# Attention kernel on one core: the value quads one to a head, the fade multiplied by ScalarE in late tiles, tile 1's rows squared earlier

## The edit

Three parts.

1. **Quads.** The quad s = 6 of a tile moves to the next tile, behind the scores of the second piece in head 0 (in tile 15 it stays where it was). Quads 0, 2 and 4 go to the second half of heads 1, 2 and 3, in every tile alike (in tile 15 quad 4 goes ahead of head 3). `stage_p` moves to head 1. In opening tiles `a_max_spread` moves ahead of the late piece, `a_subtract` ahead of the row maxima, the wait for the new query behind `norm_a`, `a_sum` behind the last half of the projection. GpSimd's order follows.
2. **Fade.** ScalarE multiplies the first piece of the first map by `fade`, in place, in one instruction behind the one that makes the factor. VectorE's `join` of that piece waits for it and needs one instruction per bank instead of two.
3. **Start.** `square_a(2)` goes ahead of the gates' wait, behind the tanh of the decode rows; `chain_x(1)` goes ahead of the decode rows' gate on VectorE.

```diff
@@ filler (TensorE)
+                    if opens:
+                        a_max_spread(g)
-                elif (h, half) == (0, 1):
-                    if opens:
-                        a_max_spread(g)
-                    else:
-                        if len(cuts(t)) == 2:
-                            k_transposes(j)
-                        else:
-                            value_quad(t, 0, g)
+                elif (h, half) == (0, 1):
+                    if not opens and len(cuts(t)) == 2:
+                        k_transposes(j)
+                    if t:
+                        value_quad(t - 1, 6, (t - 1) // 4)
...
-                            value_quad(t, 0, g)
-                    else:
-                        value_quad(t, 2, g)
+                    value_quad(t, 0, g)
...
-                    value_quad(t, 2 if opens else 4, g)
+                    value_quad(t, 2, g)
                 elif (h, half) == (3, 0):
+                    if t == NT - 1:
+                        value_quad(t, 4, g)
                     project_a(j, 3, 0)
-                    if opens:
-                        value_quad(t, 4, g)
                 else:
                     q_transposes(j)
+                    project_a(j, 3, 1)
                     if opens:
                         a_sum(g)
-                    project_a(j, 3, 1)
+                    if t < NT - 1:
+                        value_quad(t, 4, g)
@@ main loop (TensorE)
-                            if h == 0 and t % 4:
-                                value_quad(t, 0, t // 4)
...
-                        value_quad(t, 6, t // 4)
+                        if t == NT - 1:
+                            value_quad(t, 6, t // 4)
@@ fades (ScalarE)
                 act.activation(fade[:, h % 2, :], dm[:, h % 2, :], ACT.Exp).then_inc(fade_done, 1)
+                act.wait_ge(fade_done, FADE[t, h] + 1)
+                first = Pr[:, PLACE[t, h, 0][0], 0:cuts(t)[0][1]]
+                act.activation(first, first, ACT.Copy, scale=fade[:, h % 2, 0:1]).then_inc(faded, 1)
@@ join (VectorE)
+                    ve.wait_ge(faded, FADE[t, h] + 1)
                     for o, n in banks(t, c):
                         a1, a2 = p1[:, o:o + n], p2[:, o:o + n]
-                        link(ve.tensor_scalar(a2, a2, w4[:, 2:3], None, ALU.mult))
-                        ve.scalar_tensor_tensor(out=a1, in0=a1, scalar=fade[:, h % 2, 0:1], in1=a2,
+                        ve.scalar_tensor_tensor(out=a1, in0=a2, scalar=w4[:, 2:3], in1=a1,
                                                 op0=ALU.mult, op1=ALU.add).then_inc(a_done, 1)
@@ start (ScalarE, then VectorE)
             act.activation(zX[0:TR, :], tmpD[0:TR, :], ACT.Tanh, scale=0.5).then_inc(thX, 1)
+            square_a(2)
...
             act.wait_ge(gx_st, 16)
-            square_a(2)
...
+            chain_x(1)
             ve.wait_ge(thX, 1)
...
-            chain_x(1)
             scale_x(1)
@@ tile loop (VectorE), two pieces
+                        if h == 0 and opens:
+                            a_subtract(g)
                         row_max(t, h, 1)
...
-                            new_query(g)
-                            a_subtract(g)
@@ tile loop (GpSimd)
-                value_pages(t, 0)
                 if t == NT - 1:
                     next_weights(3)
                 if t + 1 < NT:
                     x_store(t + 1)
                     pool.wait_ge(pj_free, pj.done((1, t + 1)))
                     k_store(t + 1)
                 if t == NT - 2:
                     next_weights(1)
+                value_pages(t, 0)
...
-                if t % 4:
-                    value_pages(t, 4)
+                value_pages(t, 4)
                 if t + 1 < NT:
                     pool.wait_ge(pj_free, pj.done((2, t + 1)))
                     v_store(t + 1)
-                if t % 4 == 0:
-                    value_pages(t, 4)
                 value_pages(t, 6)
```

More of the change, by code:

```diff
@@ L321, in build @@
         first_full = sem("first_full"); first_ev = sem("first_ev"); first_g = sem("first_g"); thX = sem("thX"); gx_made = sem("gx_made"); gx_st = sem("gx_st"); gx_in = sem("gx_in"); hg_in = sem("hg_in")
-        s_full = sem("s_full"); m_done = sem("m_done"); p_done = sem("p_done"); fade_in = sem("fade_in"); fade_done = sem("fade_done")
+        s_full = sem("s_full"); m_done = sem("m_done"); p_done = sem("p_done"); fade_in = sem("fade_in"); fade_done = sem("fade_done"); faded = sem("faded")
         a_done = sem("a_done"); pv_done = sem("pv_done"); sq_done = sem("sq_done"); normed = sem("normed")
@@ L1082, in filler_b @@
                     a_exponent(t // 4)
-                    stage_p(t, t // 4)
                 elif h == 0 and len(cuts(t)) == 2 and j < NT:
@@ L1148, in _ @@
             for t in range(NT):
-                if t % 4:
-                    stage_p(t, t // 4)
                 for h in range(H):
                     after_h = (t, h + 1, 0) if h + 1 < H else (t + 1, 0, 0) if t + 1 < NT else None
+                    if h == 1:
+                        stage_p(t, t // 4)
                     filler_a(t, h)
@@ L1592, in _ @@
                                 a_weights(g)
-                        elif h == 0 and opens:
-                            new_query(g)
-                            a_subtract(g)
-                        else:
+                        elif not (h == 0 and opens):
                             key_products(t, s, g)
@@ L1605, in _ @@
                         elif h == 0 and opens:
+                            new_query(g)
                             key_slot(t, s, g)
```

## The computation

```
s = einsum('bqhcd,bkhcd->bhcqk', qi, kf) * Dh ** -0.5       # two score maps per head, c = 0, 1
p = softmax(where(k_pos <= q_pos, s, -inf), axis=-1)
a = p[:, :, 0] - lam * p[:, :, 1]
o = einsum('bhqk,bkhv->bqhv', a, vf)                         # 4 heads, 128 value columns each
y = rms_norm(o, subln_w) * (1 - lam_init) * silu(gate)
```

## Baseline

| | before |
|---|---|
| median of 3 runs | 2117.64 us (2114.46 to 2125.52) |
| profiled execution | 2115.08 us, of which the span is 2113.5 |
| TensorE matmul busy | 1931.5 us (91%) |
| VectorE busy | 1610.6 us (76%) |
| ScalarE busy | 522.1 us (25%) |
| GpSimd busy | 232.1 us (11%) |
| phase A, from the span's start to the first matmul of phase B | 1074.6 us |

### Its profile

One profiled execution on the slowest core, in us unless ns is written; L12 is line 12 of the kernel. 1 busy time (PEld: TensorE's weight loads), 2 busy tenths in 40 slices (PEclk: granted clock), 3 DMA queues, 4 the chain that ended last, 5 costly groups with the idle time before them and its releaser, 6 DMA issues.

```text
span 2113.5 us, 31697 instructions
## 1 busy us (share of the span) xinstructions
PE 1931.5 (91%) x9642; PEld 1193.9 (56%) x9642; DVE 1610.6 (76%) x3464; ACT 522.1 (25%) x1290; POOL 232.1 (11%) x448
## 2 busy tenths in 40 slices
PE   7899999988998988987787999999999999999887
PEld 4445445544444454544465777677667777677543
DVE  3688767776777787877758888888889887988853
ACT  2233323333333433433320111111111111111110
POOL 1000122211111111111040000000000000000030
PEclk9999999999899999998898999999999999999978
DMA  6354566644344334355365565555555555555573
GB/s 236 120 165 159 162 199 207 195 142 141 130 150 155 119 115 160 118 191 214 100 205 170 174 194 181 173 185 180 170 190 174 176 183 175 182 187 186 162 240 123
DMA packets 166687, 358.69 MB, mean 170 GB/s; under 512 B 21188, under 2 KB 26068, under 8 KB 166528
## 3 DMA queue, kind: packets, MB, share of 16 engines
q1 hardware_dynamic: 132112, 241.46, 35.3%
q0 software_dynamic: 34416, 115.29, 16.6%
HBM read 324.62 MB, written 32.05 MB: 169 GB/s over the span
## 4 chain that ended last, share of the span: by engine, by line
PE 39%; DVE 9%; ACT 2%; issue 1%; SPq 0%; DMA 0%; DVEq 0%; ACTq 0%
PE PS L741 18%; PE PS L812 9%; PE PD L516 3%; PE PS L851 2%; DVE sc L1362 2%; DVE Kt L1357 2%; PE PO L873 1%; PE PS L935 1%; PE PO L874 1%; PE PS L879 1%; PE PT L756 1%; PE PS L891 1%; DVE Pr L2227 1%; DMA Kt<-in_cache_k_dram 0%; ACT normw L1209 0%
## 5 line engine op out<-in xcount | busy, mean ns | idle before, releaser
L413 PE MATMUL PT<-W,xT 128*128 128x512 f32 x960 | 441.5, 609 | 1.3 <-ACT xT L994 1.3
L1357 DVE TENSOR_TENSOR Kt<-Kt,qb 128x1024 f32<-128x1024 f32 x256 | 311.6, 1217 | 23.3 <-DMA Kt<-in_cache_k_dram 22.6
L1362 DVE TENSOR_REDUCE sc<-Kt 128x16 f32<-128x1024 f32 x256 | 312.1, 1219 | 8.0
L741 PE MATMUL PS<-W,normw 128*128 128x256 f32 x1024 | 304.6, 379 | 0.0
L413 PEld LDWEIGHTS PT<-W,xT 128*128 128x128 f32 x960 | 181.2, 197 | 198.0 <-issue 195.9
L812 PE MATMUL PS<-region 128*128 128x512 f32 x512 | 232.9, 598 | 3.4 <-ACT region L1222 3.4
L741 PEld LDWEIGHTS PS<-W,normw 128*128 128x128 f32 x1024 | 194.6, 190 | 26.4
L1031 ACT ACTIVATE Pr<-PS,negm 128x512 f32<-128x512 f32 (+7 forms) x192 | 165.3, 864 | 169.8 <-DVE negm L1376 152.2
L482 PE MATMUL PO<-region,PTs 128*128 128x128 f32 x1088 | 150.4, 290 | 28.4 <-issue 27.6
L458 PE MATMUL PS<-region,Q 64*128 64x512 f32 (+3 forms) x640 | 152.6, 589 | 14.9 <-ACT Pr L1031 14.9
L482 PEld LDWEIGHTS PO<-region,PTs 128*128 128x128 f32 x1088 | 139.1, 202 | 46.9 <-issue 35.1
(11 more groups left out here) (377 smaller groups left out, 2388.1 us busy)
## 6 DMA issues: line engine op xcount, KB each, us to landing
Kt<-in_cache_k_dram SPq DMA_DIRECT2D x512, 256.0 KB, 3.1
Vt<-in_cache_v_dram POOLq DMA_DIRECT2D x192, 256.0 KB, 4.2
Vt<-in_cache_v_dram SPq DMA_DIRECT2D x136, 256.0 KB, 3.4
PTs<-in_cache_v_dram SPq DMA_DIRECT2D x64, 256.0 KB, 4.6
W<-in_w_in_dram SPq DMA_DIRECT2D x4, 2048.0 KB, 18.8
xT_scratch<-xT POOLq DMA_DIRECT2D x16, 512.0 KB, 6.2
W<-in_w_in_dram POOLq DMA_DIRECT2D x4, 2048.0 KB, 9.9
Pr<-in_cache_v_dram SPq DMA_DIRECT2D x32, 256.0 KB, 4.5
```

The lines of the kernel that those rows point to most:

```text
L413: mm = pe.matmul(Pj, xT[:, c, :], W[:, b, c, :], start=(c == 0), stop=(c == DC - 1))
L741: mm = pe.matmul(PS[:, BANK[b], a], rowsx, W[:, b, c, a], start=(c == 0 and a.start == 0), stop=(c == DC - 1), skip_group_check=True)
L1357: link(ve.tensor_tensor(kp, kp, qb[:, :].unsqueeze(1).to_broadcast([P, 2, G]), ALU.mult))
L1362: ve.tensor_reduce(sc[:, g % 2, bass.ds(r16, 2), :].rearrange("p a c -> p (a c)"), kp.rearrange("p a (c d) -> p (a c) d", d=64), X, ALU.ad ...
```

## Timing with the edit

The edit saved 1.7% of the run time.

The changed kernel takes **2078.2 us** (median of four runs, 2077.64 to 2080.61). The kernel before took 2116.15 in the runs beside it (2114.46 to 2125.52). The ratio is 0.9828, with a 95% interval of 0.9803 to 0.9854: 31 to 42 us less. The forecast was 2077.0. The span of the profiled execution (from its first to its last instruction) fell from 2113.5 to 2079.0, by 34.5 us, where my sum said 38.1. That closeness is luck in part: the kernel before, run again beside the experiments, has medians of 2114.56, 2112.89 and 2113.32, and against these the gain is 34.7 to 36.4 us.

What follows compares the result with a forecast made beforehand. TensorE (91% busy) bounds tiles 5 to 7, the VectorE and ScalarE chain tile 15. Terms 8.0 + 13.1 + 7.7 + 7.5 + 3.3 - 1.5 = 38.1; 2115.1 - 38.1 = 2077.0 us, range 2066 to 2096.

Steps and rivals of the forecast that it cites:

- Start: Ahead of tile 1: early squares remove TensorE's 4.61 us wait and slow matmuls, 8.0 us, bounds 4.6 and 8.3.
- so I take it as kept: 2.5 more: Sixteen projection matmuls at the start: clock stays full, so 7.03 us instead of 9.53, 2.5 us more gained.
- Fade: Tiles 8 to 15: VectorE loses one 490 ns instruction per bank, 13.1 us gained, bounds 0 and 23.5.
- Quads: Head 3 waits go: 7.7 us in tile 4, 7.5 in tile 8, 3.3 in tile 12, less 1.5 for `a_max_spread`.
- the 2.0 us for `a_sum`: Head 3 of tiles 8 and 12: the query copy wait of 1.99 us goes under the half projection.
- the quad in head 0 costs nothing: Head 0 of late tiles: the quad covers the 1.64 us wait, the later gap grows equally, gain nothing.
- The collision of weights and keys: Tile 15: added weights and an earlier queue start leave the keys' arrival unchanged, zero, bounds -1 and +5.6 us.
- Rival 2: Head 0 of five late tiles: matmuls behind the gaps stay at 2.4 GHz, 10 us more, 2067, chance 0.12.
- rival 1: Late heads: ScalarE's copy takes the place of VectorE's product, the fade's 13.1 us fall away, 2090.1, chance 0.15.
- Rival 3: Head 3, tiles 4 and 8: VectorE late next, half of 18.5 lost; start clock stays low; 2089.6, chance 0.1.
- Rivals 4 and 5: Page loads late in every tile, 2147.8 us, chance 0.02; only the start gains, 2107 us, chance 0.03.

Runs made afterwards that it cites:

- experiment 1: The kernel before with the start part alone (tile 1's rows squared early, root ahead of the decode rows' gate): 2110.07 us, ratio 0.9973.
- experiment 7: The changed kernel with a second ScalarE copy of the first piece onto itself in all 32 heads of tiles 8 to 15: 2098.6 us.
- experiment 6: The kernel before with quad 4's pages ahead of the V store in opening tiles and `a_sum` behind the last half projection: 2109.1 us.
- experiment 4: The kernel before with one GpSimd edit, quad 4's pages issued ahead of the V store in opening tiles too: 2108.75 us.
- experiment 9: The changed kernel with the last two 2 MB weight loads issued in tile 15 behind quad 2's value pages: 2079.01 us.
- experiment 11: The changed kernel with quad 4 behind the first transpose of head 3's rest instead of behind its half projection: 2078.96 us.
- experiment 12: The changed kernel with the edits of experiment 9 and experiment 11, and `a_max_spread` and `a_subtract` moved back: 2073.49 us.
- experiment 2: The kernel before with the fade part alone (ScalarE multiplies the first piece, VectorE one instruction per bank): 2104.51 us, ratio 0.995.
- experiment 5: The changed kernel with the start part undone, so quads and fade together: 2084.47 us, ratio 0.9865.
- experiment 8: The changed kernel with fourteen more unused identity transposes in TensorE's idle moments between 52 and 58 us: 2078.3 us.

## Review

### Why the prediction held, point by point

**Start: 8.0, measured 6.3 in this pair of traces, 3.3 in experiment 1.** Over all kernels the way to tile 1 is 95.9 us in the mean with the late squares and 91.0 with the early ones: 4.9 us. The order of events was right: the gap of 4.61 went whole. The failed step is "so I take it as kept: 2.5 more". The earlier trace rows showed a full clock up to 56.4, and I carried it on. After that point it was 0.80 and 0.59, and the sixteen matmuls took 8.80 us, nearer the 9.53 of before than my 7.03. In the seven kernels with this start they took 8.59 to 10.16 us and, filled, 7.03 behind slow transposes. So the clock gave back almost nothing of the 2.5, and the lower bound of 4.6 was the better number.

**Fade: 13.1, measured 9.8 alone and 21.6 behind the quads** (8.8 and 19.5 from tile 1 to phase B). The term is the worst of the sum, and the total hides it: I gave the quads 17.0, and alone they gave 10.0. The two errors, 6.4 too little for the fade behind them and 7.0 too much for the quads, cancel, and that is luck. Right: the join does not wait for ScalarE with one bank and waits up to 0.18 us with two (I said at most 0.1); tile 15 gives 4.84 against 4.5. Wrong was to price it apart from the quads and only where VectorE ends a wait in the profile of before. By the rows, pages and the query copy end the waits of head 3 in that order and swallow it (+4.15 in tile 12); behind the quads VectorE is late next, and its products of 490 ns show.

ScalarE's copy is also longer than I took: 0.72 and 1.15 us against 0.60 and 1.04. Groups by line of the changed kernel and, without a scale read from SBUF (the on-chip memory), of experiment 7:

```profile
L1040 ACT ACTIVATE Pr<-Pr,fade 128x1024 f32<-128x1024 f32 x16 | 18.4, 1148 | 0.5
L1040 ACT ACTIVATE Pr<-Pr,fade 128x512 f32<-128x512 f32 x16 | 11.5, 722 | 0.5
```

```profile
L1042 ACT ACTIVATE Pr<-Pr 128x1024 f32<-128x1024 f32 x16 | 16.9, 1056 | 0.5
L1042 ACT ACTIVATE Pr<-Pr 128x512 f32<-128x512 f32 x16 | 10.1, 629 | 0.5
```

The scale read from SBUF costs 92 ns at 1024 columns and 93 at 512. The Trainium skill (ScalarE: Activation LUTs, What ACT_TABLE_LOAD costs) has about 93 ns for each such operand; the rows agree, and the earlier trace rows were copies without one.

**Quads: 18.5 less 1.5.** Tile 4: 7.7 against 8.19 measured. The parts came as said, but 3.3 us came in experiment 1 too, with no edit in these stages: how much there is to gain in them depends on when the pages happen to land, not on the order alone. Stages 8 and 9, with the fade: 8.7 against 9.38. Stages 12 and 13: 5.8 against 4.54; of the 2.0 us for `a_sum` experiment 6 showed no net gain alone. That the quad in head 0 costs nothing is right for the whole and may hide a loss: alone, part 1 is 4.8 us longer in stages 11 and 12, and with the fade they are back at the length of before (experiment 4, in which this quad is not moved, is 2.3 longer there, so the quad is not shown as the cause). Missed: the quad behind the projection no longer covers ScalarE's copy of the transposes, 0.25 us in a head with one bank, 0.35 a tile in the dense tiles 6 and 7; the reading of the order around head 3 stopped at the scores.

**The collision of weights and keys: 0; the wait changed by -0.5** (4.72 to 4.21). The value was right, the reading behind it only half (experiment 9).

**Rival 2, the clock.** Tile 11's sixteen matmuls of `values` and the projection took 1.28 + 5.18 = 6.46 us behind the gap in the kernel before:

```profile
675.28 1.28 PE L482 MATMUL PO<-region,PTs 128*128 128x128 f32 x8 [2.95 <-issue]
676.36 5.18 PE L413 MATMUL PT<-W,xT 128*128 128x512 f32 x8
```

and 2.04 + 4.93 = 6.97 after. The low stretch starts earlier and is no shorter. In stages 10 to 14 TensorE's busy time changed by -1.6, +0.5, 0.0, +0.7 and +1.2 us: over the five the clock gave nothing and took little.

**Rivals 1 and 3** did not happen, yet both have a true core. Experiment 7 prices rival 1's mechanism: 17 us of span for 27 us more of ScalarE's copies. Rival 3's "VectorE is late next" holds by the rows, and the fade, made in the same change, pays for it. (Its price of half of 18.5 us counted tile 12, which its condition leaves out.) Rivals 4 and 5 are out: no wait for pages is left in the changed kernel, but 2.9 us less of distance brings a short one back (experiment 11).

**What stays open.** What lowers the clock at 56 us. Whether the three edits of experiment 12 gain more together than apart: the 1.9 us are within what single traces scatter. Whether the 4.15 us of experiment 2 in tile 12 would come again in a second trace. And the 9.6 us of stages 12 and 13 in experiment 5 are read from rows (pages, query copy, gate, exponentials, slow matmuls), without a run that removes each alone.

### What to carry to other kernels

Two edits on the same stage are not two terms: ask which wait is late next after the first, and price the second against that. Here one edit was worth 9.8 us in the old order and 21.6 in the new. The window at full clock said nothing here about the window after it, so a term that needs the clock to stay is a bound, not a value. Two traces of the same code tell what a stage scatters by itself: here 3.3 us in the start and 3.3 in one tile, as much as some of the terms. And when a gap is filled by work moved from elsewhere, look at what that work covered where it stood.

### What the runs showed of the hardware

The granted clock averaged 0.58 in a window in which TensorE was busy in every moment (3.50 of 3.50 us, experiment 8), with no idle moment above 0.31 us ahead of it, and the same sixteen matmuls behind the same start took 8.59 to 10.16 us in seven kernels. Gaps of the same length had different prices: behind 3.28 us the 24 matmuls took 5.62 us (experiment 4), behind 3.29 us 8.49 (experiment 6). A scale operand from SBUF adds 92 to 93 ns to a ScalarE copy at both 512 and 1024 columns. Loads of 256 KB that share the DMA engines with two loads of 2 MB landed after 7.0 to 10.8 us instead of 2.6 to 4.3. And pages issued 2.5 us earlier were there only 1.1 us earlier (experiment 2, 8.3 us to their use against 6.9).
